# Depthwise conv on TensorE as eight 64x32 tiles over two time phases, with a second transfer for the way back

## What was changed

The sequences are split into even and odd frames (two phases). a2T holds each phase by itself. Sb now holds, in each half of 64 partitions, 16 channels times 2 phases times 2 shifts; a matmul with 64x32 weights reads four taps and writes 16 channels times 2 phases, over half as many columns. Per tile there are 256 matmuls of 256 columns in place of 128 of 512, at the eight places of the array made of 2 row halves and 4 column groups. All four banks of the conv are taken before its first matmul. The shuffle is 32 DMAs of 16 partitions with one run of 1087 values each, with one semaphore for each half; the output now has the phases on the partitions, so after the Silu 16 DMAs of 16 partitions (float32) carry cT back to the channel order in a new tile cU. The product into yT moves from the end of the unit to behind the gating of bv in the next unit, and reads and writes the two phases with stride 2. The passes of ScalarE over the conv's output work on 256 columns each, since bias and scale now differ by half; the computation of 1/sqrt runs over 256 columns instead of 512. Columns of w_in and rows of w_out of the gb part are permuted on the host to fit.

```diff
-        a2T = sb("a2T", [128, 4, 544], BF16)
-        Sb = sb("Sb", [128, 16, 540], BF16)
+        a2T = sb("a2T", [128, 2, 4, 272], BF16)
+        Sb = sb("Sb", [128, 16, 272], BF16)
         sgb = sb("sgb", [128, 4, TT])
-        cT = sb("cT", [128, 4, TT])
+        cT = sb("cT", [128, 4 * TT])
         csq = sb("csq", [128, 4, TT])
...
-        def views(un):
-            if un.sample:
-                return a2T[:, :, 0:128].rearrange("p m (s c) -> p m s c", c=64), Sb
-            return a2T[:, :, :].unsqueeze(2), Sb
+        def a2seg(un):
+            a = a2T[:].rearrange("p o m c -> p (o m) c")
+            return a[:, :, 0:64].rearrange("p g (s c) -> p g s c", c=32) if un.sample else a[:, :, 0:271].unsqueeze(2)
+
+        def cb(un, r):
+            return cT[:, r * un.T:(r + 1) * un.T]
+
+        def halves(ap):
+            return ap.rearrange("p (h t) -> p h t", h=2)
+
+        def by_phase(ap):
+            return ap.rearrange("p (q o) -> p o q", o=2)
...
         def pe_conv(e, un):
-            a2v, Sv = views(un)
-            if un.n % LU == 0:
+            n, TH = un.n, un.T // 2
+            if n % LU == 0:
                 e.wait_ge(s_wst, un.layer + 1)
-            e.wait_ge(s_sb, SB[un.n + 1])
-            for m in range(4):
-                key = (un.n, "conv", m)
-                pe_free(e, key)
-                for mm in range(8):
-                    for g in range(4):
-                        out = bank(key)[32 * g:32 * g + 32, 0:un.T]
-                        if un.sample:
-                            out = out.rearrange("p (s c) -> p s c", c=DEC_SEQ)
-                            rhs = Sv[:, 4 * m + g, 4 * mm:4 * mm + 64 * len(un.segs)].rearrange(
-                                "p (s c) -> p s c", c=64)[:, :, 0:DEC_SEQ]
-                        else:
-                            rhs = Sv[:, 4 * m + g, 4 * mm:4 * mm + un.T]
-                        ins = e.matmul(out, lhsT=Wst[:, 4 * m + g, mm, :], rhs=rhs, start=(mm == 0), stop=(mm == 7),
-                                       tile_position=(0, 32 * g))
-                ins.then_inc(s_grp, 1)
+            for r in CONV_ORDER:
+                pe_free(e, (n, "conv", r))
+            for q in range(4):
+                if q % 2 == 0:
+                    e.wait_ge(s_sb[q // 2], SB[n + 1])
+                c0 = (q % 2) * TH
+                for i in range(8):
+                    for R in range(2):
+                        rows = slice(64 * R, 64 * R + 64)
+                        for j in range(4):
+                            g = 4 * q + j
+                            out = bank((n, "conv", 2 * R + q // 2))[32 * j:32 * j + 32, c0:c0 + TH]
+                            if un.sample:
+                                out = out.rearrange("p (s c) -> p s c", c=16)
+                                rhs = Sb[rows, g, 2 * i:2 * i + 64].rearrange("p (s c) -> p s c", c=32)[:, :, 0:16]
+                            else:
+                                rhs = Sb[rows, g, 2 * i:2 * i + TH]
+                            ins = e.matmul(out, lhsT=Wst[rows, g, i, :], rhs=rhs, start=(i == 0), stop=(i == 7),
+                                           tile_position=(64 * R, 32 * j))
+                        if i == 7 and q % 2:
+                            ins.then_inc(s_grp, 1)
 
         def pe_stats(e, un):
+            TH = un.T // 2
+            if un.n == 0:
+                e.wait_ge(s_ones, 16)
             for b, kind in enumerate(["mean", "sq"]):
                 key = (un.n, kind, 0)
                 pe_free(e, key)
                 e.wait_ge(s_cadd, 6 * un.n + 5 + b)
-                e.matmul(bank(key)[:, 0:un.T], lhsT=onesb[:], rhs=csum[:, b, 0:un.T], start=True, stop=True).then_inc(s_grp, 1)
+                for h in range(2):
+                    ins = e.matmul(bank(key)[:, 0:TH], lhsT=onesb[:], rhs=csum[:, b, h * TH:h * TH + TH], start=(h == 0),
+                                   stop=(h == 1))
+                ins.then_inc(s_grp, 1)
...
         def act_cs(e, un):
-            n, l, T = un.n, un.layer, un.T
-            for m in range(4):
-                e.wait_ge(s_cn, 8 * n + 2 * m + 2)
-                e.activation(out=cT[:, m, 0:T], in_=cT[:, m, 0:T], func=AF.Silu, scale=bgc(l, m),
-                             bias=bbc(l, m)).then_inc(s_cs, 1)
+            n, l, TH = un.n, un.layer, un.T // 2
+            for r in range(4):
+                e.wait_ge(s_cn, 8 * n + 2 * r + 2)
+                for h in range(2):
+                    c = cb(un, r)[:, h * TH:h * TH + TH]
+                    ins = e.activation(out=c, in_=c, func=AF.Silu, scale=cvc(l, 1, r, h), bias=cvc(l, 2, r, h))
+                ins.then_inc(s_cs, 1)
...
         def act_gb(e, un):
             n, T = un.n, un.T
-            if n and not un.sample:
-                e.wait_ge(s_yb, 4 * n)
+            prev = n - 2 if n and units[n - 1].sample else n - 1
             for m in range(4):
                 key = (n, "gb", m)
                 e.wait_ge(s_grp, pb.full(key))
+                if n and not un.sample:
+                    e.wait_ge(s_yb, 4 * prev + m + 1)
                 e.activation(out=b_gb(un, m), in_=bank(key)[:, 0:T], func=AF.Silu).then_inc(s_ev["A"], 1)
 
         def act_conv(e, un):
-            n, l, T = un.n, un.layer, un.T
+            n, l, TH = un.n, un.layer, un.T // 2
             if n:
                 e.wait_ge(s_ya, 4 * n)
-                e.wait_ge(s_yb, 4 * n)
+                e.wait_ge(s_un, 256 * n)
             else:
                 e.wait_ge(s_vec, 16)
-            for m in range(4):
-                key = (n, "conv", m)
+            for r in CONV_ORDER:
+                key = (n, "conv", r)
                 e.wait_ge(s_grp, pb.full(key))
-                e.activation(out=cT[:, m, 0:T], in_=bank(key)[:, 0:T], func=AF.Identity, bias=cbc(l, m), scale=1.0)
-                e.activation(out=csq[:, m, 0:T], in_=bank(key)[:, 0:T], func=AF.Square, bias=cbc(l, m),
-                             scale=1.0).then_inc(s_ev["A"], 1)
+                for h in range(2):
+                    t = slice(h * TH, h * TH + TH)
+                    e.activation(out=cb(un, r)[:, t], in_=bank(key)[:, t], func=AF.Identity, bias=cvc(l, 0, r, h), scale=1.0)
+                    ins = e.activation(out=csq[:, r, t], in_=bank(key)[:, t], func=AF.Square, bias=cvc(l, 0, r, h), scale=1.0)
+                ins.then_inc(s_ev["A"], 1)
...
         def dve_yb(e, un):
             n, T = un.n, un.T
+            e.wait_ge(s_un, 256 * (n + 1))
             for m in range(4):
-                e.wait_ge(s_cs, 4 * n + m + 1)
-                e.tensor_tensor(out=yT[:, 4 + m, 0:T], in0=cT[:, m, 0:T], in1=b_gb(un, m), op=ALU.mult).then_inc(s_yb, 1)
+                e.tensor_tensor(out=by_phase(yT[:, 4 + m, 0:T]), in0=cU[:, 0:4 * T].rearrange("p (o m t) -> p m o t", o=2, m=4)[:, m], in1=by_phase(b_gb(un, m)),
+                                op=ALU.mult).then_inc(s_yb, 1)
 
...
                 for s, (c0, w) in enumerate(segs):
-                    ins = e.scalar_tensor_tensor(out=a2v[:, m, s, HIST:HIST + w], in0=b_tanh(un, m)[:, c0:c0 + w], scalar=1.0,
-                                                 in1=bank(key)[:, c0:c0 + w], op0=ALU.add, op1=ALU.mult)
+                    ins = e.scalar_tensor_tensor(
+                        out=seg[:, m::4, s, 15:15 + w // 2], in0=by_phase(b_tanh(un, m)[:, c0:c0 + w]), scalar=1.0,
+                        in1=by_phase(bank(key)[:, c0:c0 + w]), op0=ALU.add, op1=ALU.mult)
                 if un.last:
...
         def dve_rstd(e, un):
-            n, T = un.n, un.T
+            n, T = un.n, un.T // 2
...
         def dve_cnorm(e, un):
             n, T = un.n, un.T
             e.wait_ge(s_rs, 9 * n + 9)
-            for m in range(4):
-                e.tensor_tensor(out=cT[:, m, 0:T], in0=cT[:, m, 0:T], in1=mean_sb[:, 0:T], op=ALU.subtract).then_inc(s_cn, 1)
-                e.wait_ge(s_cn, 8 * n + 2 * m + 1)
-                e.tensor_tensor(out=cT[:, m, 0:T], in0=cT[:, m, 0:T], in1=rstd_b[:, 0:T], op=ALU.mult).then_inc(s_cn, 1)
+            mean = mean_sb[:, 0:T // 2].unsqueeze(1).broadcast_to([128, 2, T // 2])
+            rstd = rstd_b[:, 0:T // 2].unsqueeze(1).broadcast_to([128, 2, T // 2])
+            for r in range(4):
+                c = halves(cb(un, r))
+                e.tensor_tensor(out=c, in0=c, in1=mean, op=ALU.subtract).then_inc(s_cn, 1)
+                e.wait_ge(s_cn, 8 * n + 2 * r + 1)
+                e.tensor_tensor(out=c, in0=c, in1=rstd, op=ALU.mult).then_inc(s_cn, 1)
...
                 dve_bv(e, un)
+                if n:
+                    dve_yb(e, units[n - 1])
                 if un.sample:
-                    dve_yb(e, units[n - 1])
                     dve_vbn(e, un)
                     dve_vshift(e, un)
                     dve_out(e, units[n - 1], un)
...
                     dve_nav(e, un)
                     continue
...
                 dve_sgu(e, un)
-                if n + 1 == NU or not units[n + 1].sample:
```

(108 more changed lines are left out.)

30 lines of the change are left out of this document (16 added, 14 removed).

## The program it belongs to

```python
def depthwise_causal_conv(hist, a, w, b):          # width 31, 512 channels
    full = jnp.concatenate([hist, a], axis=1)
    out = lax.conv_general_dilated(full, w[:, None, :], window_strides=(1,), padding='VALID',
                                   dimension_numbers=('NWC', 'WIO', 'NWC'), feature_group_count=W_B)
    return out + b, full[:, -CONV_STATE:]

def layer(x, conv_hist, ...):                      # x: (streams, frames, 1024)
    h = jnp.einsum('bsd,de->bse', x, w_in)
    u, v, ga, bv, bg, gb = jnp.split(h, ...)       # six blocks of 512
    y_a = gelu(u) * spatial_gating(layer_norm(gelu(v)), a_ws, a_bias) * silu(ga)
    c, new_hist = depthwise_causal_conv(conv_hist, bv * sigmoid(bg), b_conv_w, b_conv_b)
    y_b = silu(layer_norm(c)) * silu(gb)
    y = concatenate([y_a, y_b], axis=-1) @ w_out
    return layer_norm(ALPHA * x + y), new_hist, v
```

## The kernel as it stood

| | |
|---|---|
| time, median of 3 runs | 2195.45 us (2194.56 to 2195.52) |
| span of the profiled execution | 2192.0 us on the slowest core (cores from 2177.2 to 2192.0) |
| PE (TensorE matmul) busy | 2095.7 us, 96% of the span |
| DVE (VectorE) busy | 1514.0 us, 69% |
| ACT (ScalarE) busy | 1016.7 us, 46% |
| POOL (GpSimd) busy | 914.4 us, 42% |
| conv matmuls (L372), 4352 of them | 235.8 us busy |
| TensorE on the chain that ended last | 89% of the span |
| DMA packets, bytes | 209447, 283.07 MB |
| mean granted TensorE clock | 0.981 |

### Its profile

How to read it: one execution, slowest core, us unless ns; L and a number is a source line. 1 busy time by engine, 2 the same in 40 slices (tenths; PEclk the granted TensorE clock), 3 DMA queues, 4 the chain that set the end, 5 groups by cost and what they waited for, 6 DMA issues and landing times.

```text
span 2192.0 us, 42497 instructions; the slowest of 8 cores (2177.2 to 2192.0 us)
## 1 busy us (share of the span) xinstructions
PE 2095.7 (96%) x14052; PEld 963.8 (44%) x14052; DVE 1514.0 (69%) x2371; ACT 1016.7 (46%) x1871; POOL 914.4 (42%) x1271
## 2 busy tenths in 40 slices
PE   6699999999889999999999999999999999999994
PEld 2244444444434444444444444444444444444442
DVE  2476666786667666778676677666667866666775
ACT  2354444554445444455434555444455544445552
POOL 1234544453533454445344344344334434433443
PEclk9899999999999999999999999999999999999996
DMA  9866456455636655645898434453444434344232
GB/s 157 172 157 149 108 136 136 124 131 141 126 82 157 156 111 126 137 128 145 185 172 186 122 109 126 120 135 90 125 122 110 124 120 123 103 125 121 93 111 64
DMA packets 209447, 283.07 MB, mean 129 GB/s; under 512 B 94224, under 2 KB 162192, under 8 KB 205392
## 3 DMA queue, kind: packets, MB, share of 16 engines
q1 hardware_dynamic: 191920, 229.24, 39.1%
q0 software_dynamic: 17312, 51.12, 14.4%
HBM read 140.20 MB, written 85.54 MB: 103 GB/s over the span
## 4 chain that ended last, share of the span: by engine, by line
PE 89%; SPq 3%; DMA 3%; DVE 2%; issue 1%; POOL 1%; ACT 0%; DVEq 0%; POOLq 0%; ACTq 0%
PE pb L339 48%; PE pb L430 19%; PE pb L372 10%; PE pb L351 10%; SPq L1021 2%; PE pb L414 1%; DMA w_gb<-wb 1%; SPq L1011 1%; DMA Sb<-a2T 1%; PE pb L381 1%; DMA w_ga<-wb 1%; DVE yT L663 0%; DVE xres L669 0%; DVE cT L783 0%; DVE csq L758 0%
## 5 line engine op out<-in xcount | busy, mean ns | idle before, releaser
L430 PE MATMUL pb<-w_o,yT 128*128 128x512 bf16 (+1 forms) x2080 | 461.6, 383 | 14.1 <-DVE yT L663 14.1
L683 DVE SCALAR_TENSOR_TENSOR xres<-xres,pb 128x512 f32<-128x512 f32 (+1 forms) x260 | 173.2, 685 | 350.2 <-PE pb L430 350.2
L492 ACT ACTIVATE nt_a<-xres 128x512 bf16<-128x512 f32 (+1 forms) x260 | 162.6, 626 | 359.8 <-DVE xres L683 359.3
L430 PEld LDWEIGHTS pb<-w_o,yT 128*128 128x128 bf16 (+1 forms) x2080 | 205.5, 99 | 264.2 <-issue 23.9
L914 POOL TENSOR_TENSOR tT<-tT,tmpa 128x512 f32<-128x512 f32 x128 | 181.9, 1451 | 328.1 <-ACT tmpa L575 328.1
L879 POOL TENSOR_TENSOR psc<-pst 128x2 f32<-128x2 f32 (+1 forms) x130 | 85.2, 656 | 530.2 <-ACT nt_a L492 529.9
L372 PE MATMUL pb<-Sb,Wst 128*32 128x512 bf16 (+1 forms) x4352 | 235.8, 375 | 20.4 <-DMA Sb<-a2T 20.4
L339 PE MATMUL pb<-xT,w_bg 128*128 128x512 bf16 (+1 forms) x1088 | 233.1, 373 | 16.9 <-DMA w_bg<-wb 16.8
L339 PE MATMUL pb<-xT,w_bv 128*128 128x512 bf16 (+1 forms) x1088 | 232.5, 372 | 14.4 <-DVE csq L793 13.5
L513 ACT ACTIVATE sgb<-pb 128x512 f32<-128x512 f32 x128 | 76.4, 597 | 363.1 <-PE pb L339 363.1
L339 PE MATMUL pb<-xT,w_ga 128*128 128x512 bf16 (+1 forms) x1088 | 228.7, 368 | 6.1 <-ACT vn L553 3.3
(11 more groups left out here) (102 smaller groups left out, 2566.7 us busy)
## 6 DMA issues: line engine op xcount, KB each, us to landing
Sb<-a2T SPq DMA_DIRECT2D x512, 135.0 KB, 3.7
xres<-xp SPq DMA_DIRECT2D x64, 512.0 KB, 7.7
x1f<-xres SPq DMA_DIRECT2D x64, 512.0 KB, 2.8
xres<-x1f SPq DMA_DIRECT2D x64, 512.0 KB, 6.2
yp<-xres SPq DMA_DIRECT2D x64, 512.0 KB, 2.8
x1b<-xres POOLq DMA_DIRECT2D x64, 256.0 KB, 4.8
xT<-xpT POOLq DMA_DIRECT2D x15, 1024.0 KB, 9.7
w_o<-wb POOLq DMA_DIRECT2D x4, 1024.0 KB, 25.2
```

Source lines behind the costliest of these rows:

```text
L430: ins = e.matmul(bank(key)[:un.pt, :], lhsT=yT[:, k, 128 * j:128 * j + un.pt], rhs=W["o0" if n2 == 0 else "o1"][:, k, :], start=(k == 0), ...
L492: e.activation(out=junk[:PT, n2, :], in_=xres[j][:PT, 512 * n2:512 * n2 + 512], func=AF.Square, accum_out=pst[:PT, j, 1, n2:n2 + 1]).then_ ...
L683: e.scalar_tensor_tensor(out=xres[j][:PT, 512 * n2:512 * n2 + 512], in0=xres[j][:PT, 512 * n2:512 * n2 + 512], scalar=ALPHA, in1=bank(key) ...
```

## Expected

The prediction took TensorE to bound the kernel where the change acts. Its terms summed as 2195 - 112 + 16 x 0.5 + 16 x 2.7 + 13 = 2147, stated as 2145 us, range 2090 to 2205 us.

## On the chip

New time over old: 1.0673, so slower.

The kernel got slower: by the runs that are compared, 1.0673 times the time before (95% interval 1.0652 to 1.0695), 2339.6 and 2344.9 us against 2192.9 to 2195.5 us. The median of all four runs was 2394.12 us; two of them, 2443 and 2484 us, ran with the cores of one die at a lower clock than the others, and are left out of the ratio.

The account below looks back on a forecast made before the run.

Parts of the forecast that it names:

- The gain: Prompt-tile conv on TensorE: 3.5 us instead of 7.0 at the same rate per column, 112 us off over 32 tiles.
- issue allows that: Conv on TensorE: 256 matmuls in 3.5 us need one per 13.7 ns; the sample tile showed 11 ns each.
- The price of an issue: Sync queue: one transfer per 0.606 us even where small; 32 for the shuffle and 16 for the way back.
- The wait for Sb in layer 1: Ahead of the conv's second half in layer 1: queue entries end near 37 us, some 2.7 us lost per tile.
- The transpose of x: Sync queue in layer 1: a transpose of 4.4 us, now queued behind the way back.
- The way back just fits: Next tile's yT product: way back landed by about 16 us, out projection asks at 20.7 us.
- The end: End of the kernel: the way back adds about 13 us once.
- the price of the queue: Sync queue's cost in the sum: 16 x 0.5 in layer 0, 16 x 2.7 in layer 1, 13 us at the end.
- The way to the other side that was named: Issue and landing 0.15 us dearer per transfer: 4 us more per tile, about 2215 us; slower by over 0.2% had 0.25.

## Review

### Why the prediction was wrong

The prediction was 2145 us, faster by 50 us; the change made the kernel slower by 6.7%, some 148 us. The main cause is the queue of the Sync engine: it issues the 32 transfers of the shuffle, the 16 of the way back and, in layer 1, a transpose one behind the other, so Sb (the conv's input) and cU (its output back in channel order) come late, and TensorE, which bounded the kernel before (96% busy), stands and waits. With the same bytes in 4 issues a tile instead of 48 (the move to other partitions left out) the changed kernel took 0.977 of the time before instead of 1.067, about 197 us less. The second cause, a smaller one, is that the new conv did not hold its rate over a whole tile.

- **The gain: the conv takes 3.5 us instead of 7, and issue allows that. Nearly right for a burst, wrong for the tile.** The burst is good: 128 of the 256 matmuls take 1.94 us, which is 3.9 us for a conv against 7.09 before. But with the transfers made cheap the change brought only about 50 us (2195 x 0.0226), not 112, and a prompt tile took 62.2 us in the median where it had taken 63.9, a gain of 1.7 us. The step that failed is "issue allows that", which was read off 128 matmuls of the sample tile in 1.41 us. Cutting the old conv into 512 matmuls of the same total width, which asks for the same rate, made the old kernel 10.6% slower, with gaps of mostly 1 to 3 us about every 128 matmuls; cut into 256 at half the rate it lost 0.2%. A stretch of 128 could not show it: with the transfers made cheap, no conv had its gap before the 146th matmul. The Trainium skill, page "TensorEngine Tiling (Array Packing)", section "Available Configurations", lists eight tiles of the array for 64x32 and four for 128x32. The trace agrees for the array itself: 128 matmuls of 256 columns in 1.94 us against 128 of 512 in 7.09 us.
- **The price of an issue: one transfer per 0.606 us, even where they are small. A little too low.** One issue took 0.589 us in the median, but 32 of them took 20.6 to 23.3 us, 0.64 to 0.73 us from one to the next, where the forecast had 19.4. In the kernel before 16 of them had already taken 11.79 us, 0.74 each. The way back began earlier than forecast, at 1.6 us of the tile instead of 3.5, which made up for a part: in the 13 steady tiles of layer 1 (all but its first two and its last) the issues ended at 37.0 to 39.7 us of the tile, where the forecast had 37. The Trainium skill, page "DMA: Bandwidth & Descriptors", section "Rules for kernel authors", has it as a rule to put many small transfers together, since under 64 KB one pays mostly overhead. The runs agree: 48 issues of 34 or 64 KB held the queue for some 31 us of each tile, and the same bytes in 4 issues saved about 197 us.
- **The wait for Sb in layer 1: some 2.7 us in a tile. Too small, and its price in clock was left out.** In the 13 steady tiles TensorE waited 2.9 to 4.9 us. The half of the conv behind it then took 2.8 to 3.7 us instead of 1.94, as the granted clock was 0.50 to 0.65 there, at or near the lower of its two levels of 1.2 and 2.4 GHz; the sum had nothing for that. With the transpose behind the shuffle the wait was 0.3 to 2.4 us, and in ten of the 13 tiles that half kept the full clock.
- **The transpose of x: 4.4 us on the queue. Right in the steady tiles only.** At the change of layer the transposes held the queue for 27.0, 17.5 and 9.7 us. Before the change they did so too (26.2 and 15.4 us), but from the start of the tile on, and only 16 issues had to follow. After it they begin some 13 us into the tile, behind the way back, and 32 issues follow. The longest, of 15 us and more, are those that were issued while weights of the next layer were on their way. These three tiles lost 44.6 us, and the sum had nothing for them. Moving the transpose behind the shuffle alone gave back 70 to 75 us in all.
- **The way back just fits: wrong in layer 0, right in the steady tiles of layer 1.** In those tiles of layer 1 TensorE never waited for the product yT. In layer 0 TensorE waited for it in 12 of the first 15 prompt tiles, 0.6 to 4.8 us each, 25.4 us in all. The forecast had the way back landed by about 16 us of the tile; in layer 0 it landed at 18 to 20 us in most tiles, 6 to 8 us behind its last issue, against 13 to 15 us and 2 to 3 us in the steady tiles of layer 1. In one such tile, where TensorE waited 2.7 us, the load of xT had been issued 3.1 us before the last transfer of the way back. That it is this collision is not shown; with the way back in 2 DMAs, issued earlier, it landed at 6 to 8 us, 2.4 us behind its last issue, in most tiles of layer 0, and the waits in the prompt tiles were gone.
- **The end: about 13 us once. Too few.** The last sample tile with the end took 18.8 us more, and the sample tile of layer 0, where the out projection waited 15.3 us for the way back of the tile before, 17.6 us more, for which the sum had nothing: a short tile has no other work to cover 16 issues and a landing.

In the sum: with the transfers in 4 issues the gain was 50 us instead of 112, and the price of the queue, the changed kernel against that one, was about 197 us instead of 64: 2195 - 50 + 197 = 2342. The two meet the measured time by construction, as both are taken against the same third kernel; the 50 still hold some 14 us that TensorE waits longer for yT than before (28.3 us against 14.1). The way to the other side that was named, dearer issues, had the right place and part of the mechanism: from one issue to the next it was 0.04 to 0.12 us more, under the 0.15 that it asked for. What it left out are the long transposes (moving them gave back 70 to 75 us), the late way back in layer 0 and the clock behind each wait; how the rest of the 197 us divides among these and the dearer issues, the runs do not separate.

### What to carry to other kernels

Count the issues of each queue per tile, not only the bytes, and lay them out in the order of the program: a late producer (here the Silu and the transpose) holds back every transfer behind it, and the dearest instance of a long entry, not the usual one, sets the loss. Here issuing a transfer of 16 partitions took 0.59 us and one of 128 partitions, with 16 times the bytes, 0.63 us (medians). When matmuls get smaller, check how long TensorE can take them at the new rate, in a stretch as long as the new one; a short stretch proves nothing.

### What the runs showed of the hardware that was not expected

- TensorE ran 128 matmuls with their weight loads at one per 15 ns (1.94 to 1.97 us), and in a longer stretch at that rate it stood, mostly for 1 to 3 us, with nothing to wait for: for the first time behind the 146th to the 250th matmul of the new conv, and from then on, in the old conv in 512 matmuls, behind each 127 or 128. In that conv this gave 179.5 us of gaps, 96 of them, and one packet more on the instruction queue for each 128 matmuls. The gaps stand at the same matmul of the same tile in kernels that reach it at different times (behind the 152nd and the 219th in two tiles that one kernel reached 66 and 70 us after the other). That the fetch of instructions is the cause is inferred from this count, the spacing and the places; nothing was run that changes the fetch alone.
- A transposing DMA of 512 rows held the issuing queue for 3.7 to 6.3 us in the steady tiles. At the change of layer it was long when weights were in flight at its issue: 26.2 and 15.4 us before the change, 27.0 and 17.5 us after it, 42.4 us with the shuffle in 2 DMAs. Issued with none in flight it took 4.4 us before the change, 9.7 us after it, and 6.0, 3.7 and 7.4 us where it stood behind the shuffle. No run moved the loads of the weights alone, so that they are the cause is not shown.
- After a wait of 3.5 us in an otherwise full tile the granted clock was 0.56 over the next 3.3 us; after 2.0 us it stayed at 1.0. The length of the wait alone does not settle it: on another core of the same execution the same half of a conv ran at 1.0 behind a wait of 3.5 us (1.94 us for its 128 matmuls).
